# Output gate of a hybrid encoder layer: partial sums on VectorE, one product with ones, and a new order of the weight slots

## What was changed

The gate slots leave TensorE. VectorE multiplies each landed gate slot by the column of the conditioning vector that belongs to its rows, and adds it to a 128x512 sum in SBUF; two such sums take turns. After 16 slots one product with ones adds the 128 rows and spreads the result, and VectorE adds it to the bias row as before. A gate slot has no place of its own in TensorE's order any more (WIDTH 0). The fillings of the kv slots are dealt anew: one own or proj_a slot for kv slots 0 to 23, 28 to 35 and 38 to 53; two gate slots for kv slots 24 to 27, none for 28 and 29 and from 62 on, one for every other. So two blocks of proj_a (0 and 1) and own block 13, in this order after own block 12, are done inside the stretch, and the proj_a blocks 2 and 3 stay behind it. The waits on the NAT bank follow the new order. In the diff, further waits on `used` that only change from `LAST_SLOT[..] + 1` to `USED[LAST_SLOT[..]]` are cut.

```diff
@@ -73,17 +73,15 @@
             units.insert(2, units.pop(4))
         slots += mixed(units, fill, [2] * 8 + [1] * 4)
     slots += block("own", 10) + block("own", 11)
-    fill = block("own", 12) + block("own", 13)
-    for c in range(4):
-        fill += block("gate", c)
-    for j in range(4):
-        fill += block("proj_a", j, HEADS)
-    counts = [2] * 52 + [1] * 8 + [0] * 4
-    for c in range(4):
-        end = 24 + 8 * c
-        counts[end] -= 1
-        counts[end + 1] += 1
-    slots += mixed([slot for b in range(4) for slot in block("kv", b)], fill, counts) + fill
+    fill = block("own", 12) + block("proj_a", 0, HEADS) + block("proj_a", 1, HEADS) + block("own", 13)
+    gates = [slot for c in range(4) for slot in block("gate", c)]
+    for i, slot in enumerate(slot for b in range(4) for slot in block("kv", b)):
+        fills = 1 if i < 24 or 28 <= i < 36 or 38 <= i < 54 else 0
+        count = 2 if 24 <= i < 28 else 0 if i in (28, 29) or i >= 62 else 1
+        slots += [slot] + fill[:fills] + gates[:count]
+        del fill[:fills], gates[:count]
+    for j in (2, 3):
+        slots += block("proj_a", j, HEADS)
     for kind, count in (("proj_b", HEADS), ("out", KT)):
         for j in range(4):
             slots += block(kind, j, count)
@@ -110,7 +108,7 @@
 LAST_OF = {(half, j): max(k for k in range(KT) if ada_tile(k, half) == j) for half in range(2) for j in range(4)}
 AT = {slot: n for n, slot in enumerate(SLOTS)}
 
-WIDTH = [4 if slot[0] == "kv" or (slot[0] == "unit" and slot[2] < 2) else 1 for slot in SLOTS]
+WIDTH = [0 if slot[0] == "gate" else 4 if slot[0] == "kv" or (slot[0] == "unit" and slot[2] < 2) else 1 for slot in SLOTS]
 PLACE = [sum(WIDTH[:n]) for n in range(len(SLOTS) + 1)]
 HEAD0 = AT["unit", 0, 0, 0]
 GRID = PLACE[AT["unit", 1, 0, 0]] - PLACE[HEAD0]
@@ -130,6 +128,8 @@
 
 
 SPLIT = [slot[0] != "gate" for slot in SLOTS]
+USED = [sum(SPLIT[:n + 1]) for n in range(len(SLOTS))]
+GATED = [n + 1 - USED[n] for n in range(len(SLOTS))]
 PART, PART_BEFORE, PLACES = [], [], []
 for at, (what, b, *_) in enumerate(SLOTS):
     if not SPLIT[at]:
@@ -149,7 +149,7 @@
 
     ends, end = [], 0
     for n in range(len(SLOTS)):
-        while end < len(SLOTS) and end <= n + LEAD[PLACES[n]] and PART_BEFORE[end] < n:
+        while end < len(SLOTS) and USED[end] <= USED[n] + LEAD[PLACES[n]] and PART_BEFORE[end] < n:
             end += 1
         ends.append(end)
     return ends
@@ -274,7 +274,7 @@
 y_q qn qT_ps qT at_ps at s_load sa_ps vn sb_ps ss_new s_out so ss_o y_o on ot_ps o_hi o_lo
 own_free own_done kv_free_act kv_free_dve k_sq k_x k_y k_y2 k_fin ck_load k_out q_sq q_x q_y q_fin
 kT_ps kT bias_load bias qk p_max p_exp p_inv pt_ps pt pv on_b otb_ps
-gate_row gate_ps gate_sb gb_load mrg_a mrg mT_ps m_hi m_lo x_tail0 x_tail1 y_sb y_out0 y_out1 cs_ps cs_sb cs_out
+gate_sum gate_ps gate_sb gb_load mrg_a mrg mT_ps m_hi m_lo x_tail0 x_tail1 y_sb y_out0 y_out1 cs_ps cs_sb cs_out
 """.split()
 
 COND_STEP = {n: i + 1 for i, n in enumerate(("cT_ps", "cT_e", "cT", "cz"))}
@@ -323,6 +323,7 @@
         modT = sb("modT", [P, 2 * KT])
         vecT = sb("vecT", [P, 2, P])
         cz = sb("cz", [P, KT, 32])
+        cv = sb("cv", [P, KT])
         gz = [P, HEADS, T]
         beta, gg, Gc, nGc, eG, egl = (sb(n, gz) for n in ("beta", "gg", "Gc", "nGc", "eG", "egl"))
         glb = sb("glb", [P, 2, HEADS, T])
@@ -355,7 +356,7 @@
         xT = sb("xT", [P, KT, N], where=begin)
         xn = [sig[:, 4 * i:4 * i + 4, :].rearrange("p a n -> p (a n)") for i in range(2)]
         wba = sb("wba", [P, KT, 32], where=begin)
-        cv, ce = sb("cv", [P, KT], where=begin), sb("ce", [P, KT], where=begin)
+        ce = sb("ce", [P, KT], where=begin)
         vrow = sb("vrow", [P, 2, P], where=begin)
         crow = sb("crow", [KT, P], where=begin)
         modr = sb("modr", [P, WIDE], where=begin)
@@ -410,6 +411,10 @@
         xo, yo = kB[:, 1, 2:4, :], vB[:, 0, 0:2, :]
 
 
+        gsum = [mrow[:, :], cz[:, :, :].rearrange("p k n -> p (k n)")]
+        SPREAD_AT = [PLACE[AT["kv", i // KT, i % KT]] for i in (27, 37, 56, 63)]
+
+
         K_AT, V_AT = [end_of("kv", 0), end_of("kv", 2)], [end_of("kv", 1), end_of("kv", 3)]
         PROJ_A_BANK, PROJ_BANK = (NAT, NAT, NAT, 0), (2, 3)
 
@@ -518,7 +523,7 @@
                 if LAND_BEFORE[n] >= 0 and SPLIT[LAND_BEFORE[n]]:
                     sp.wait_ge(s[LOW[LAND_BEFORE[n]][0]], LOW[LAND_BEFORE[n]][1])
                 elif LAND_BEFORE[n] >= 0:
-                    sp.wait_ge(s["used"], LAND_BEFORE[n] + 1)
+                    sp.wait_ge(s["gate_sum"], GATED[LAND_BEFORE[n]])
                 if n > WINDOW_END and LAND[n] >= RAW:
                     sp.wait_ge(s["o_lo"], HEADS)
                     sp.wait_ge(s["kT_ps"], HEADS)
@@ -546,7 +551,7 @@
 
             act.wait_ge(*arrival(n))
             if PART_BEFORE[n] >= 0:
-                act.wait_ge(s["used"], PART_BEFORE[n] + 1)
+                act.wait_ge(s["used"], USED[PART_BEFORE[n]])
             act.activation(by_block(part(n, 0)), by_block(landing(n)), ACT.Copy).then_inc(s["hi"], 1)
 
         def split_lo(eng, n, sem):
...
@@ -1172,13 +1177,16 @@
                               (V_AT[g] + BAND["o_scale"] + V_STEP * i, ob_scale(h)), (V_AT[g] + BAND["o_low"] + V_STEP * i, ob_low(h))]
 
 
-            def gate_row(c):
-                def go():
-                    dve.wait_ge(s["used"], LAST_SLOT["gate", c] + 1)
-                    if c:
-                        dve.wait_ge(s["gate_ps"], c)
-                    dve.tensor_copy(mrow[:, :], ps[:, NAT, :]).then_inc(s["gate_row"], 1)
-                return go
+            def gate_part(n, c, k):
+                dve.wait_ge(*arrival(n))
+                total = gsum[c % 2]
+                if k == 0:
+                    if c >= 2:
+                        dve.wait_ge(s["gate_ps"], c - 1)
+                    dve.tensor_scalar(total, landing(n), col(cv, k), None, ALU.mult).then_inc(s["gate_sum"], 1)
+                    return
+                dve.wait_ge(s["gate_sum"], GATED[n] - 1)
+                stt(total, landing(n), col(cv, k), total, ALU.mult, ALU.add).then_inc(s["gate_sum"], 1)
 
             def gate_add(c):
                 def go():
@@ -1191,14 +1199,14 @@
             def merge_a(j):
 
                 def go():
-                    dve.wait_ge(s["used"], LAST_SLOT["proj_a", j] + 1)
+                    dve.wait_ge(s["used"], USED[LAST_SLOT["proj_a", j]])
                     dve.wait_ge(s["own_free"], 10)
                     stt(sig[:, j, :], sig[:, j, :], 1.0, bank(PROJ_A_BANK[j]), ALU.add, ALU.mult).then_inc(s["mrg_a"], 1)
                 return go
 
             def merge(j):
                 def go():
-                    dve.wait_ge(s["used"], LAST_SLOT["proj_b", j] + 1)
+                    dve.wait_ge(s["used"], USED[LAST_SLOT["proj_b", j]])
                     if j:
                         dve.wait_ge(s["mT_ps"], j)
                     link(stt(m1[:, :], sig[:, 4 + j, :], 1.0, bank(PROJ_BANK[j % 2]), ALU.add, ALU.mult))
...
@@ -1224,7 +1232,7 @@
                     link(dve.tensor_tensor(y, bank(STA + j % 2), gate[:, SLOT * j:SLOT * (j + 1)], ALU.mult))
                     dve.tensor_tensor(y, y, xo[:, j % 2, :], ALU.add).then_inc(s["y_sb"], 1)
                 return go
-            steps += [(end_of("gate", c), gate_row(c)) for c in range(4)] + [(end_of("gate", c) + 4, gate_add(c)) for c in range(4)]
+            steps += [(SPREAD_AT[c] + 5, gate_add(c)) for c in range(4)]
             steps += [(end_of("proj_a", j), merge_a(j)) for j in range(4)]
             steps += [(end_of("proj_b", j), merge(j)) for j in range(4)] + [(end_of("proj_b", j) + 3, merged_low(j)) for j in range(4)]
             steps += [(end_of("out", j) + 1, residual(j)) for j in range(4)]
@@ -1357,6 +1365,8 @@
                 for ahead in turn_of(n):
                     if ahead >= EARLY_MORE:
                         split_lo(dve, ahead, "lo_dve")
+                if slot[0] == "gate":
+                    gate_part(n, *slot[1:])
                 for place in range(PLACE[n], PLACE[n + 1]):
                     run(place, head_steps, steps)
             for place in range(PLACE[-1], PLACE[-1] + 4):
@@ -1751,10 +1761,16 @@
 
             def gate_spread(c):
                 def go():
-                    pe.wait_ge(s["gate_row"], c + 1)
-                    mm(bank(NAT), ones[:, :], mrow[:, :], start=True, stop=True).then_inc(s["gate_ps"], 1)
-                return go
-            steps += [(end_of("gate", c) + 3, gate_spread(c)) for c in range(4)]
+                    pe.wait_ge(s["gate_sum"], KT * (c + 1))
+                    if c < 2:
+                        pe.wait_ge(s["mrg_a"], c + 1)
+                    elif c == 2:
+                        pe.wait_ge(s["own_free"], 14)
+                    else:
+                        pe.wait_ge(s["gate_sb"], c)
+                    mm(bank(NAT), ones[:, :], gsum[c % 2], start=True, stop=True).then_inc(s["gate_ps"], 1)
 ```

(37 more changed lines are left out.)

## What the kernel has to compute

```python
mod = silu(c) @ ada_w + ada_b                   # ada_w: 2048 x 6144
shift, scale, gate = jnp.split(mod, 3, axis=-1)
h = rms_norm(x, norm_w) * (1 + scale[:, None, :]) + shift[:, None, :]
z = h @ w_in                                    # one combined projection
(qkv_a, gate_a, b_a, a_a, q_b, k_b, v_b, gate_b, m_a, m_b) = jnp.split(z, _split_points(), axis=-1)
...                                             # A: gated delta rule; B: banded attention
merged = sigmoid(m_a) * (o_a @ w_proj_a) + sigmoid(m_b) * (o_b @ w_proj_b)
y = x + gate[:, None, :] * (merged @ w_out)
```

## Where the time went without the edit

| what | value |
|---|---|
| time, median of 3 (range) | 1071.15 us (1070.54 to 1073.3) |
| profiled execution, its own time | 1072.74 us |
| span of that execution, slowest core | 1070.9 us (cores: 1058.9 to 1070.9) |
| PE busy | 967.2 us, 90% |
| DVE busy | 507.1 us, 47% |
| ACT busy | 449.2 us, 42% |
| POOL busy | 531.2 us, 50% |
| moved by DMA | 200.99 MB, mean 188 GB/s |
| gate matmuls (line 1838) | 38.4 us busy, x128, 604 ns each |

### Its profile

The page is one execution under the profiler, slowest core; times in us unless marked ns, Lnnn a source line. Parts: engine busy times, 40 slices in busy tenths (PEclk is TensorE's granted clock), DMA queues, the critical chain, the costliest instruction groups (busy, mean ns, idle before and its releaser), DMA issues.

```text
span 1070.9 us, 17358 instructions; the slowest of 8 cores (1058.9 to 1070.9 us)
## 1 busy us (share of the span) xinstructions
PE 967.2 (90%) x6584; PEld 682.9 (64%) x6584; DVE 507.1 (47%) x937; ACT 449.2 (42%) x971; POOL 531.2 (50%) x503
## 2 busy tenths in 40 slices
PE   2776777899999999999999999999999998999887
PEld 0221145778787877878787876886555555777654
DVE  1012463445546455455546485336302117448766
ACT  1231133435354454545454565443311113447664
POOL 2002154756667676858676687567310128532221
PEclk9988988899999999999999999999999999999989
DMA  9998953454555554545556477667763665679996
GB/s 248 290 301 280 320 163 108 118 151 111 162 138 164 148 150 138 158 137 148 152 130 174 128 208 224 164 186 211 218 213 121 186 205 153 148 216 277 268 288 203
DMA packets 137605, 200.99 MB, mean 188 GB/s; under 512 B 11293, under 2 KB 63766, under 8 KB 136884
## 3 DMA queue, kind: packets, MB, share of 16 engines
q1 hardware_dynamic: 129024, 184.59, 59.9%
q10 hardware_dynamic: 8052, 14.66, 4.6%
q0 software_dynamic: 448, 0.65, 0.5%
HBM read 197.20 MB, written 2.66 MB: 187 GB/s over the span
## 4 chain that ended last, share of the span: by engine, by line
PE 67%; DMA 15%; DVE 7%; POOL 5%; issue 3%; ACT 2%; SPq 0%; ACTq 0%; POOLq 0%
PE ps L1843 29%; PE ps L1867 15%; DMA wide_raw<-in_ada_w 9%; PE ps L1588 3%; PE ps L1838 3%; PE ps L1828 3%; DMA raw<-in_w_out 3%; POOL wlo L557 3%; PE ps L1530 2%; PE ps L1862 2%; PE ps L1659 2%; DVE wlo L557 1%; PE ps L1646 1%; ACT whi L550 1%; DVE H L557 1%
## 5 line engine op out<-in xcount | busy, mean ns | idle before, releaser
L557 POOL TENSOR_TENSOR wlo<-raw,whi 128x512 fp32r<-128x512 f32 x213 | 289.8, 1370 | 272.4 <-ACT whi L550 271.6
L1843 PE MATMUL ps<-whi,H 128*128 128x512 f32 x892 | 328.9, 416 | 18.4 <-DVE wlo L557 10.5
L550 ACT ACTIVATE whi<-raw 128x512 fp32r<-128x512 f32 x340 | 208.2, 632 | 218.9 <-DMA raw<-in_w_in 97.5
L1843 PEld LDWEIGHTS ps<-whi,H 128*128 128x128 f32 x892 | 169.9, 191 | 89.0 <-issue 21.4
L557 DVE TENSOR_TENSOR wlo<-raw,whi 128x512 fp32r<-128x512 f32 x127 | 106.6, 844 | 163.6 <-ACT whi L550 163.0
L1843 PE MATMUL ps<-wlo,H 128*128 128x512 f32 x446 | 177.1, 397 | 0.0
L1867 PE MATMUL ps<-H,whi 128*128 128x512 f32 x352 | 120.4, 424 | 1.3 <-POOL wlo L557 1.3
L557 POOL TENSOR_TENSOR Ol<-raw,Oh 128x512 fp32r<-128x512 f32 x69 | 94.2, 1374 | 43.3 <-ACT Oh L550 43.2
L1828 PE MATMUL ps<-wide_raw,cz 128*32 128x512 f32 x256 | 70.5, 718 | 43.1 <-DMA wide_raw<-in_ada_w 41.6
L1843 PEld LDWEIGHTS ps<-wlo,H 128*128 128x128 f32 x446 | 85.5, 192 | 12.2 <-issue 0.5
L1495 POOL TENSOR_TENSOR H<-xT,H 128x512 fp32r<-128x512 f32 x12 | 17.9, 1495 | 114.1 <-ACT H L851 114.1
(11 more groups left out here) (298 smaller groups left out, 1549.8 us busy)
## 6 DMA issues: line engine op xcount, KB each, us to landing
raw<-in_w_in SPq DMA_DIRECT2D x384, 256.0 KB, 3.3
wide_raw<-in_ada_w SPq DMA_DIRECT2D x64, 512.0 KB, 9.4
raw<-in_ada_w SPq DMA_DIRECT2D x64, 256.0 KB, 4.2
raw<-in_w_out SPq DMA_DIRECT2D x40, 256.0 KB, 8.0
raw<-in_w_proj_a SPq DMA_DIRECT2D x24, 256.0 KB, 4.2
raw<-in_w_proj_b SPq DMA_DIRECT2D x20, 256.0 KB, 6.5
sig<-in_x ACTq DMA_DIRECT2D x4, 1024.0 KB, 11.9
gA<-in_w_out SPq DMA_DIRECT2D x12, 256.0 KB, 7.8
```

What stands on the lines that cost most here:

```text
L550: act.activation(by_block(part(n, 0)), by_block(landing(n)), ACT.Copy).then_inc(s["hi"], 1)
L557: eng.tensor_tensor(by_block(part(n, 1)), by_block(landing(n)), by_block(part(n, 0)).bitcast(F32), ALU.subtract).then_inc(s[sem], 1)
L1843: ins = mm(out, x, part(n, low), start=first and m == 0, stop=final and m == 2)
```

## Timing with the edit

Change in run time: -1.5%.

| what | before | after |
|---|---|---|
| time, median of 4 runs each | 1070.85 us | 1057.3 us |
| ratio, 95% interval | | 0.9845 (0.9815 to 0.9875) |
| span of the profiled execution, slowest core | 1070.9 us | 1053.1 us |
| PE busy / DVE busy | 967.2 / 507.1 us | 932.5 / 552.9 us |

The change made the kernel 1.5% faster, some 16.6 us (0.0155 x 1070.85). The forecast was 36 us. (The median of the times includes one disturbed run of 1072.7 us; the ratio doesn't.)

The account below looks back on a forecast made before the run. The prediction took TensorE as the limit in the stretch of the kv slots: 38.7 us of gate slots plus 3.4 and 2.6 us of waits saved make 44.7, less 8.7 of losses gives 36 us, hence 1035 us, range 1025 to 1049.

Parts of the forecast that it names:

- the work taken away: Stretch of the kv slots: 38.7 us of gate slots plus waits of 3.4 and 2.6 us leave TensorE, 44.7 us in all.
- 8.7 us in the forecast: Judged losses: 5 us late low parts of weights, 2 us proj_a's third block, 1.7 us loads; not read from rows.
- the products that leave TensorE: Stretch of the kv slots: 32 pairs of gate slots removed, 1.21 us each, save 38.7 us.
- TensorE's waits around the gate go with its products: Stretch of the kv slots: waits for gate loads, 3.4 us, and the gate's sum in the shared bank, 2.6 us, vanish.
- the cost would lie in the last quarter: Last quarter of kv stretch: about 14 gate slots add 9.7 us to busy VectorE; late low parts of weights cost 5 us.
- 1.7 us for loads: Stretch of the kv slots: loads need the same bytes in less time, costing 1.7 us, by judgement.
- the part behind the kv slots keeps its length: Stage behind the kv slots: its length was to stay unchanged.
- the forecast had 2 us: Wait of proj_a's third block for the last gate sum: 2 us, by judgement.
- the sums on VectorE: Stretch of the kv slots: 64 multiply-adds of about 0.69 us, 44 us, with room in the first three quarters.
- The strongest way to the other side: VectorE's ordered gate waits hold up splits and softmax over 0.7 us per gate slot (45 us), near 1076 us; slower 0.04.

## Afterwards

### Why the prediction was wrong

The forecast was 1035 us, 36 us faster, range 1025 to 1049; the change took 1057.3 us, 16.6 us faster by the ratio. The direction and the work taken away were right. What was wrong is how much of it comes back as waits: 8.7 us in the forecast, 29.3 us on the chip (44.7 - 15.4, where 15.4 us is what the profiled executions lost from the first kv slots on: 22.0 us fewer in the stretch of the kv slots, 6.6 us more behind it).

**The main cause.** Taking the gate products from TensorE made each turn of the landing ring shorter, while VectorE, which now frees the places of the gate slots, did so late in two of the four kv blocks; with the same six places the ring could no longer hide the time from a load's issue to the release of its place. The forecast had no term for the ring's places and none for the clock. The kernel is still faster because the products that left were on the limiting engine; it is only 16.6 us faster because TensorE then stood still for splits of late landings and for gate additions, and ran at a lower clock behind the longer of these stops. With eight places in the kv stretch and two additions moved up by two places in VectorE's order, and nothing else changed, the kernel took 0.9651 (0.9602 to 0.97) of the time before, which is 1034 us by the scale of the forecast; that this is the number of the forecast says little for it, as the forecast had neither edit. With eight places alone the kernel took 0.9726, with the earlier additions alone 0.9796, with the change as it was 0.9845 and, in a second measurement, 0.9831.

**Right: the products that leave TensorE.** A pair of gate slots was taken to cost 1.21 us with what it slows beside it, 38.7 us in all. In the stretch of the kv slots (medians of the cores, the four blocks added up) TensorE's idle time rose from 12.5 to 26.8 us, while the length fell by 22.0 us. Its busy time thus fell by 36.3 us. The low clock (length times one less the granted clock) rose from 1.5 to 13.1 us; were all of that spent in products, the work at full clock would have fallen by up to 47.9 us. The term was of the right size. The 12 products of a kv slot took 2.77 us, against 2.73 as said.

**Wrong: that TensorE's waits around the gate go with its products.** The forecast counted 6.0 us as saved, 3.4 us for gate loads and 2.6 us for the addition that empties the bank of the gate's sum. The first are gone. The second stayed, since blocks of other slots now wait for the same bank, and grew: from 2.7 to 7.7 us at the median of the cores, to 12.5 us on the slowest.

**Wrong: that the cost would lie in the last quarter.** The forecast saw VectorE's room in the first three quarters and put 5 us on late splits in the last. But the second quarter became longer, 75.4 to 80.0 us, with 13.0 us idle and up to 7.2 us of low clock; the last one, with ten 3-product fillings fewer, stayed at 74 us. VectorE scales keys in the second quarter, and now also frees the landing places of the gate slots. From the landing of a gate slot to the release of its place it took 4.9 us there and 6.2 us in the last quarter, against 4.1 and 3.9 us in the first and third. Over half of the DMA queue's own waits are for VectorE's sums. Here are the largest of the changed kernel, 690 to 945 us (in total, times, longest), and behind them the one that the sums replaced, of the kernel before:

```profile
SPq L531 <- POOL wlo L562: 65.8, 39, 4.5
SPq L531 <- DVE cz L1189: 62.7, 25, 8.3
SPq L531 <- DVE mrow L1189: 38.9, 23, 5.6
...
SPq L526 <- PE ps L1838: 75.7, 27, 10.6
```

A load is issued only when its place is free, and 101.6 us of the queue's waits (62.7 + 38.9) end with a sum. In the kernel before, TensorE freed the places of gate slots, and the queue waited 75.7 us for it (core 1 in both). All the queue's waits together were 193.8 us before and 182.7 us after, so they alone show no loss; such waits cost nothing while loads still land in time. ScalarE, the next in line, shows that they no longer did: its waits for landings between 690 and 940 us rose from 77.7 to 93.3 us, and eight places brought them to 57.7 us.

**Wrong: 1.7 us for loads.** The term was reckoned by bytes, and there is none for the places that the loads land in. From 740 to 750 us, the 10 us with the fewest bytes, DMA moved 80 GB/s, and yet the chain of waits of the changed kernel has this there (start, length, what; pieces of 0.02 us are left out):

```profile
738.76 2.82 DVE kB L1122 x3
741.59 0.66 DVE cz L1189
742.25 1.68 DVE wlo L562
743.95 9.97 DMA raw<-in_w_in
753.94 0.64 ACT whi L555
754.61 1.09 DVE wlo L562
755.71 5.66 DMA raw<-in_w_in
```

VectorE scales keys, adds a sum and makes a split, and only then is the place free for the next load. One load after the other is waited for from its issue on, 9.97 and 5.66 us. Why the first took 9.97 us is not settled; the five weight loads issued between 742 and 748 us all took 7.3 to 10.5 us. At the median a load of w_in took 4.3 us to land between 700 and 925 us (3.7 before, core 1 in both), and a split of 0.63 us and another of 0.7 to 1.8 us follow; from the issue of a gate load to the release of its place it was 9.1 us in the mean (8.8 before). Six places turn in two kv slots with two fillings each. By TensorE's products alone such a kv slot now takes 3.5 us with one own or proj_a slot among its fillings (2.77 + 3 x 0.23) and 2.8 us with two gate slots, where before it was 3.9 to 4.2. So a turn of the products fell from some 8 us to between 5.6 and 7 us, and the time that a place is taken did not fall. Eight places alone took 12.9 us from the stretch (8.7 us beside the change's second run), but only 2.2 us from the kernel before. The Trainium skill's page "Perfetto Trace Analysis", section "Optimization Strategy", says that the same gap repeating on the engine that should be saturated can mean too few buffers for the next tile. The gaps here are not all of one length, but the remedy agrees: two more buffers gave 8.7 to 12.9 us.

**Wrong: that the part behind the kv slots keeps its length.** It grew from 105.3 to 111.9 us. Here is VectorE's order at that point, in the changed kernel (start, length, what, what it waited for):

```profile
932.46 1.23 DVE L562 TENSOR_TENSOR wlo<-raw,whi 128x512 fp32r<-128x512 f32 x1 [3.14 <-ACT whi L555]
937.41 0.69 DVE L562 TENSOR_TENSOR wlo<-raw,whi 128x512 fp32r<-128x512 f32 x1 [3.72 <-ACT whi L555]
938.06 1.36 DVE L562 TENSOR_TENSOR wlo<-gA,whi 128x512 fp32r<-128x512 f32 x2
939.41 0.69 DVE L562 TENSOR_TENSOR H<-qB,H 128x512 fp32r<-128x512 f32 x1
940.02 1.88 DVE L1100 TENSOR_TENSOR vB<-ps,shared 128x512 f32<-128x512 f32 x3
941.82 0.68 DVE L562 TENSOR_TENSOR H<-raw,H 128x512 fp32r<-128x512 f32 x1
942.41 0.68 DVE L1196 TENSOR_TENSOR kB<-ps,kB 128x512 f32<-128x512 f32 x1
```

and TensorE at the same point:

```profile
937.41 0.40 PE L1851 MATMUL ps<-whi,H 128*128 128x512 f32 x1
943.24 0.77 PE L1851 MATMUL ps<-whi,Oh 128*128 128x512 f32 x1 [5.44 <-DVE kB L1196]
943.81 0.63 PE L1851 MATMUL ps<-wlo,Oh 128*128 128x512 f32 x1
944.24 0.63 PE L1851 MATMUL ps<-whi,Ol 128*128 128x512 f32 x1
```

The third block of proj_a needs the bank that the last gate sum is in. The addition that empties it takes 0.68 us, but stands behind five splits of weight slots and three evacuations of values (line 1100). The product with ones that it reads was over by about 935.7 us, while VectorE stood idle, for 3.72 us up to 937.41 us, for the data of the first of these splits. TensorE stopped at 937.81 us, and all of its stop is then VectorE's work ahead of the addition. All eight cores show this wait, with 5.2 to 5.4 us. TensorE stood for 5.44 us here, for which the forecast had 2 us, and then its products began every 0.43 us in place of 0.23, which is the lower of the two levels, 1.2 GHz in place of 2.4; the mean granted clock from 941.2 to 951.2 us was 0.69. With two additions two places earlier the part took 104.9 us. The Trainium skill's page "TensorE: Matmul & The Clock Gate", section "HAM oscillation — how this bites in real kernels", tells of waits for data after which TensorE's products start again at half rate. Here the wait is for a bank, and this trace agrees, with 0.43 us against 0.23.

**A term too small, and minor: the sums on VectorE.** Put at 44 us by a row of 690 ns, they took 57.9 us on the slowest core: a multiply-add took 0.75 us at the median, 0.92 in the mean, up to 1.78. The row was of two that read a PSUM bank, and the sums read SBUF alone. With 60 of the 64 cut to 32 columns, which took 26 us of VectorE's work away, the stretch of the kv slots was 4.1 to 8.3 us shorter, and the part behind it was 111.7 us, as with full sums.

**The strongest way to the other side** in the forecast, VectorE's ordered waits holding up splits at each gate slot, was in part the right mechanism. On the slowest core VectorE stood for the landing of a gate slot 5 times, 9.9 us in all, and not at all 64, so the kernel stayed faster.

What stays open: the change also dealt the fillings anew, and the sums on VectorE with the fillings as they were before weren't run. How much the two gate slots behind each of kv slots 24 to 27 add to the loss in the second quarter is not told apart from the rest. Nor is the share of bandwidth: no run made the gate loads smaller. The shorter turn of the ring and VectorE's late release in two blocks are not told apart either, since two more places help against both.

### What to carry to other kernels

When work leaves the limiting engine, work out anew how long one turn of each buffer ring now takes, and set it against the time from issue of a load to its last reader; a ring that was just long enough gives part of the gain back as waits, and in this kernel two more places returned 9 to 13 us. Look also at which engine frees a place after the change, and what else it does in that stage. An operation of 0.7 us that releases a bank belongs ahead of the work for later slots in an in-order engine, or it inherits their waits and their time, here 5.4 us. Where a stretch gets idle time, count the lower clock after it too.

### What was new about the hardware here

- A stop of 5.44 us was followed by products every 0.43 us in place of 0.23. Over the stretch of the kv slots, 14.3 us more idle time went with up to 11.6 us more for the low clock (medians of the cores, the four blocks added up; an upper bound). A microsecond of waiting can thus cost more than a microsecond.
- The multiply-add of 128x512 on VectorE varied from 0.74 to 1.78 us while its form stayed the same, and that of 128x32 from 0.24 to 1.35 us. The cause wasn't looked for; for the sum of a budget the mean (0.92 us) was what counted, and not the row of 690 ns of two that read a PSUM bank.
